# A hybrid decoder layer on eight cores: the first four weight units taken by column block, partly in plain fp32, with other transfers moved

## What was changed

Units 0 to 3 come from a new tensor `w_first`, laid out by block of the contraction: one transfer of 256 KB holds block k of all four units. TensorE goes through the blocks and within each through the four units, in four PSUM banks. Blocks 0 to 3 are multiplied in plain fp32 from the landed bytes; blocks 4 to 7 are split. x arrives in pieces of 1, 1, 2, 2 and 2 blocks, the first two issued by ScalarE. Units 4 and 5 arrive in halves. The side transfers are issued one by one after steps 13 to 19 of the 22 steps of FFN1. The first warm-up has 5 matmuls instead of 9. A Silu is run on a dummy element at the start. y is stored as 64 rows by SyncE and 4 rows by ScalarE, for each of its halves.

```diff
-WHOLE = (*range(U_K, U_POOL), U_F2 + 1)
+EARLY = 4
+NATIVE = 4
+HALVED = (EARLY, EARLY + 1)
+X_PIECES = ((0, 1), (1, 2), (2, 4), (4, 6), (6, 8))
+X_ON_ACT = 2
+WHOLE = (*range(EARLY), *range(U_K, U_POOL), U_F2 + 1)
 PARTS = UNITS - len(WHOLE)
 RING = 16
-PIECES = (4, 2, 2)
-FIRST = len(PIECES)
 SPLITS = 5
+EARLY_SLOT = SPLITS - (KD - NATIVE) * EARLY // KD
...
+SIDE_AT = 13
...
-WARM, LN2_WARM, H2_WARM = 9, 12, 4
+WARM, LN2_WARM, H2_WARM = 5, 12, 4
...
+        early = raw[:, 0:EARLY, :].rearrange("p s c -> p (s c)").rearrange("p (k c) -> p k c", k=KD)
+
+        def early_split(t, k):
+
+            at = EARLY_SLOT * D + (k - NATIVE) * EARLY * P
+            return t[:, :, :].rearrange("p s c -> p (s c)")[:, at:at + EARLY * P]
+
+        def landed(engine, u):
+
+            engine.wait_ge(w_in[u % RING], 16 * (u // RING + (u % RING >= EARLY)))
+
+        def load_x(engine, i):
+
+            k0, k1 = X_PIECES[i]
+            engine.dma_start(act[:, k0:k1, 0:T], a["x"][:, k0:k1, :]).then_inc(x_in[i], 16)
...
-            for u in range(FIRST):
-                for i in range(PIECES[u]):
-                    cols = piece(u, i)
-                    sp.dma_start(raw[:, u, cols], a["w"][u][:, cols]).then_inc(piece_in(u, i), 16)
-                    if u == 0:
-                        sp.dma_start(act[:, 2 * i:2 * i + 2, 0:T], a["x"][:, 2 * i:2 * i + 2, :]).then_inc(x_in[i], 16)
-            for u in range(FIRST, UNITS):
+            for k in range(KD):
+                for i in range(X_ON_ACT, len(X_PIECES)):
+                    if X_PIECES[i][0] == k:
+                        load_x(sp, i)
+                sp.dma_start(early[:, k, :], a["w_first"][k]).then_inc(k_in[k], 16)
+            for u in HALVED:
+                for i in range(2):
+                    cols = slice(i * HALF, (i + 1) * HALF)
+                    sp.dma_start(raw[:, u, cols], a["w"][u - EARLY][:, cols]).then_inc(w_in[u] if i else half_in[u - EARLY], 16)
+            for u in range(HALVED[-1] + 1, UNITS):
                 if u >= RING:
 
                     if u - RING in WHOLE:
-                        sp.wait_ge(unit_done, u - RING + 1)
+                        sp.wait_ge(unit_done, max(u - RING + 1, EARLY))
                     else:
                         sp.wait_ge(lo_done, split_no(u - RING) + 1)
-                sp.dma_start(raw[:, u % RING, :], a["w"][u]).then_inc(w_in[u % RING], 16)
+                sp.dma_start(raw[:, u % RING, :], a["w"][u - EARLY]).then_inc(w_in[u % RING], 16)
...
-                sp.dma_start(out["y"][:, cols], tok2[:, cols]).then_inc(stored, 16)
-            sp.wait_ge(stored, 16 * 8)
+                sp.dma_start(out["y"][0:OWN, cols], tok2[0:OWN, cols]).then_inc(stored, 16)
...
-            pool.wait_ge(unit_done, 1)
-            for dst, src in ((consts[:, :], a["consts"]), (vecs[:, :], a["vecs"]), (kctx[:, :], a["kctx"]),
-                             (vctx[:, :], a["vctx"]), (uctx[:, :, :], a["uctx"]), (grp_w[:, :, :], a["grp_w"]),
-                             (ln_rows[:, :, :].rearrange("p i d -> p (i d)"), a["ln_rows"].broadcast_to([N, 4 * D]))):
-                pool.dma_start(dst, src).then_inc(side_in, 16)
+            side = ((consts[:, :], a["consts"]), (vecs[:, :], a["vecs"]), (kctx[:, :], a["kctx"]),
+                    (vctx[:, :], a["vctx"]), (uctx[:, :, :], a["uctx"]), (grp_w[:, :, :], a["grp_w"]),
+                    (ln_rows[:, :, :].rearrange("p i d -> p (i d)"), a["ln_rows"].broadcast_to([N, 4 * D])))
             for f in range(NF):
                 pool.wait_ge(hid_hi_done, f + 1)
                 pool.tensor_tensor(hid[:, f, 1, :], prod[:, f % 2, :], hid[:, f, 0, :], ALU.subtract) \
                     .then_inc(hid_done, 1)
+                if 0 <= f - SIDE_AT < SIDE_DMAS:
+                    dst, src = side[f - SIDE_AT]
+                    pool.dma_start(dst, src).then_inc(side_in, 16)
...
+            def high_half(u, i):
+
+                cols = slice(i * HALF, (i + 1) * HALF)
+                s.wait_ge(w_in[u] if i else half_in[u - EARLY], 16)
+                s.activation(split_hi[:, split_no(u), cols], raw[:, u, cols], ACT.Copy) \
+                    .then_inc(hi_done if i else first_hi, 1)
...
+            for i in range(X_ON_ACT):
+                load_x(s, i)
+            s.wait_ge(warm, 1)
+            s.activation(table[:, 4:5], prod[:, 0, 0:1], ACT.Silu)
+            for i, (k0, k1) in enumerate(X_PIECES):
+                s.wait_ge(x_in[i], 16)
+                s.activation(x2[:, k0:k1, 0, :], act[:, k0:k1, 0:T], ACT.Copy).then_inc(x_hi_done, 1)
+                for k in range(max(k0, NATIVE), k1):
+                    s.wait_ge(k_in[k], 16)
+                    s.activation(early_split(split_hi, k), early[:, k, :], ACT.Copy).then_inc(early_hi, 1)
+            high_half(HALVED[0], 0)
+            high_half(HALVED[0], 1)
+            high_half(HALVED[1], 0)
             for u in range(UNITS):
                 if u in SPLIT_FIRST:
                     split_unit(split_no(u) + SPLITS)
                 after(u)
+                if u == 0:
+                    high_half(HALVED[1], 1)
+                elif u == EARLY - 1:
+                    for i in range(len(HALVED), SPLITS):
+                        split_unit(i)
                 if u not in WHOLE and u not in SPLIT_FIRST:
                     split_unit(split_no(u) + SPLITS)
+            for n in range(2):
+                s.wait_ge(y_done, n + 1)
+                cols = slice(n * HALF, (n + 1) * HALF)
+                s.dma_start(out["y"][OWN:N, cols], tok2[OWN:N, cols]).then_inc(stored, 16)
...
+            def early_units(names):
+
+                for name in names:
+                    begin(name)
+                for k in range(KD):
+                    for i, (k0, _) in enumerate(X_PIECES):
+                        if k == k0:
+                            pe.wait_ge(x_in[i], 16)
+                            if k >= NATIVE:
+                                pe.wait_ge(x_lo_done, i + 1)
+                    if k < NATIVE:
+                        pe.wait_ge(k_in[k], 16)
+                    else:
+                        pe.wait_ge(early_lo, k - NATIVE + 1)
+                    for u, name in enumerate(names):
+                        cols = slice(u * P, (u + 1) * P)
+                        bank = bank_of(name)
+                        both, part = psum[:, bank, 0:2 * T], psum[:, bank, 0:T]
+                        if k < NATIVE:
+                            ins = pe.matmul(part, early[:, k, cols], act[:, k, 0:T], start=k == 0, stop=False)
+                            continue
+                        hi, lo = (early_split(t, k)[:, cols] for t in (split_hi, split_lo))
+                        pe.matmul(part, lo, x2[:, k, 0, :], start=False, stop=False)
+                        if k == NATIVE:
+                            pe.matmul(part, hi, x2[:, k, 0, :], start=False, stop=False)
+                            ins = pe.matmul(psum[:, bank, T:2 * T], hi, x2[:, k, 1, :], start=False, stop=False)
+                        else:
+                            ins = pe.matmul(both, hi, x2[:, k], start=False, stop=k == KD - 1)
+                        if k == KD - 1:
+                            ins.then_inc(unit_done, 1)
...
+            up_names = [f"{'gu'[u % 2]}{u // 2}" for u in range(UP)]
+            early_units(up_names[0:EARLY])
+            pe.wait_ge(x_lo_done, len(X_PIECES))
+            for u in range(EARLY, UP):
+                begin(up_names[u])
+                column_unit(u, up_names[u], 0, lambda k: x2[:, k])
...
+    w_first = np.ascontiguousarray(weights[0:EARLY].reshape(EARLY, P, KD, P).transpose(2, 1, 0, 3).reshape(KD, P, EARLY * P))
```

More of the change, by code:

```diff
@@ L206, in program @@
         std = sb("std", [P, T])
-        table = sb("table", [P, 4])
+        table = sb("table", [P, 5])
         half = sb("half", [P, 2, T])
@@ L276, in program @@
         MAX, NEG_MAX, SINK, SUM, DEN, REC = range(6)
-        x_in = [sem(f"x_in{i}") for i in range(4)]
+        x_in = [sem(f"x_in{i}") for i in range(len(X_PIECES))]
+        k_in = [sem(f"k_in{k}") for k in range(KD)]
+        half_in = [sem(f"half_in{u}") for u in HALVED]
         w_in = [sem(f"w_in{i}") for i in range(RING)]
@@ L308, in program @@
         warm = sem("warm")
-        first_in = [sem(f"first_in{i}") for i in range(sum(PIECES) - FIRST)]
+        early_hi = sem("early_hi")
+        early_lo = sem("early_lo")
         first_hi = sem("first_hi")
@@ L450, in _ @@
                 cols = slice(n * HALF, (n + 1) * HALF)
-                sp.dma_start(out["y"][:, cols], tok2[:, cols]).then_inc(stored, 16)
-            sp.wait_ge(stored, 16 * 8)
+                sp.dma_start(out["y"][0:OWN, cols], tok2[0:OWN, cols]).then_inc(stored, 16)
+            sp.wait_ge(stored, 16 * 10)
         @block.gpsimd
@@ L472, in _ @@
                     .then_inc(hid_done, 1)
+                if 0 <= f - SIDE_AT < SIDE_DMAS:
+                    dst, src = side[f - SIDE_AT]
```

(50 more changed lines are left out.)

## The computation

```python
def swiglu(x, w1, w3, w2):
    return (jax.nn.silu(x @ w1) * (x @ w3)) @ w2
def ffn_half_step(x, w1, w3, w2, g, b):
    return layer_norm(ALPHA * x + 0.5 * swiglu(x, w1, w3, w2), g, b)
...
        hp = ffn_half_step(xp, ffn1_w1[l], ffn1_w3[l], ffn1_w2[l], ln1_g[l], ln1_b[l])
        mp, pu, pk, pv = mixer_prompt(hp, w_in[l], pool_w_grp[l], pool_scale[l], attn_sinks[l],
                                      w_pool_out[l], w_attn_out[l], w_out[l])
        hp = layer_norm(ALPHA * hp + mp, ln2_g[l], ln2_b[l])
        xp = ffn_half_step(hp, ffn2_w1[l], ffn2_w3[l], ffn2_w2[l], ln3_g[l], ln3_b[l])
```

## Where the time went without the edit

| what | before |
|---|---|
| median of 3 runs | 356.5 us (356.22 to 356.89) |
| the profiled execution: span of its slowest core, core 5 | 354.5 us |
| spans of the eight cores in it | 351.0 to 354.5 us |
| busy share PE / DVE / ACT / POOL | 94% / 78% / 65% / 12% |
| chain that ended last | PE 80%, DMA 7%, DVE 7% |
| plain fp32 matmuls of line 1210 in that chain (two records for each matmul of 200 columns) | 4.70 us for 28 records |
| `ln_rows`, 1088 KB, issue to landing | 19.7 us |
| first mean matmul behind FFN1 (line 1150) in that chain | at 175.69 us |
| the two stores of y, issued from 349.52 us | 0.92 us of issue; span ends at 354.5 us |

### Profiler output for the unedited kernel

How to read it: one execution, slowest core, us unless ns; L and a number is a source line. 1 busy time by engine, 2 the same in 40 slices (tenths; PEclk the granted TensorE clock), 3 DMA queues, 4 the chain that set the end, 5 groups by cost and what they waited for, 6 DMA issues and landing times.

```text
span 354.4 us, 5406 instructions; the slowest of 8 cores (351.0 to 354.5 us)
## 1 busy us (share of the span) xinstructions
PE 334.4 (94%) x2002; PEld 278.6 (79%) x2002; DVE 276.5 (78%) x378; ACT 228.8 (65%) x342; POOL 41.3 (12%) x64
## 2 busy tenths in 40 slices
PE   6895799999999999999999999999999999999990
PEld 5794799999999999999965656668656665686890
DVE  3552877777777765667798998999999899998954
ACT  4651966666666674436454698887498878878720
POOL 0410311111111110009100550000000000000000
PEclk9699699999999999999999999999999999999997
DMA  6999999999977877865249999999599999999900
GB/s 159 332 295 240 373 326 343 351 331 294 290 227 236 232 235 235 226 215 183 97 125 264 337 336 341 336 316 320 177 255 339 341 336 340 318 329 333 338 16 32
DMA packets 28578, 95.23 MB, mean 269 GB/s; under 512 B 3772, under 2 KB 5724, under 8 KB 28484
## 3 DMA queue, kind: packets, MB, share of 16 engines
q1 hardware_dynamic: 28104, 92.65, 82.1%
q0 software_dynamic: 448, 2.23, 2.4%
HBM read 94.26 MB, written 0.61 MB: 268 GB/s over the span
## 4 chain that ended last, share of the span: by engine, by line
PE 80%; DMA 7%; DVE 7%; SPq 2%; issue 1%; ACT 1%; DVEq 0%; ACTq 0%
PE psum L1100 24%; PE psum L1105 11%; PE psum L1106 11%; PE psum L1107 11%; PE psum L1099 11%; DMA raw<-in_w 7%; DVE split_lo L749 4%; PE psum L1118 2%; PE psum L1097 2%; PE psum L1210 2%; PE psum L1098 1%; SPq L426 1%; PE psum L1164 1%; PE psum L1143 1%; SPq L436 1%
## 5 line engine op out<-in xcount | busy, mean ns | idle before, releaser
L749 DVE TENSOR_TENSOR split_lo<-raw,split_hi 128x1024 fp32r<-128x1024 f32 x164 | 198.1, 1235 | 52.3 <-ACT split_hi L539 51.7
L539 ACT ACTIVATE split_hi<-raw 128x1024 fp32r<-128x1024 f32 x164 | 171.8, 1055 | 49.9 <-PE psum L1107 22.6
L1100 PE MATMUL psum<-x,split_hi 128*128 128x392 f32 x308 | 96.7, 373 | 0.0
L1099 PE MATMUL psum<-x,split_lo 128*128 128x196 f32 x308 | 81.2, 264 | 2.6 <-DVE x L1062 2.6
L1099 PEld LDWEIGHTS psum<-x,split_lo 128*128 128x128 f32 x308 | 61.2, 199 | 3.4 <-issue 3.4
L1100 PEld LDWEIGHTS psum<-x,split_hi 128*128 128x128 f32 x308 | 60.6, 197 | 0.0
L1105 PE MATMUL psum<-split_hi,x 128*68 128x512 f32 (+2 forms) x134 | 52.2, 389 | 0.0
L1106 PE MATMUL psum<-split_hi,x 128*68 128x512 f32 (+2 forms) x134 | 51.0, 381 | 0.0
L1107 PE MATMUL psum<-split_lo,x 128*68 128x512 f32 (+2 forms) x134 | 50.8, 379 | 0.0
L1100 PE MATMUL psum<-hid,split_hi 128*128 128x392 f32 x168 | 49.4, 362 | 0.0
L1099 PE MATMUL psum<-hid,split_lo 128*128 128x196 f32 x168 | 42.8, 255 | 0.0
(11 more groups left out here) (211 smaller groups left out, 361.9 us busy)
## 6 DMA issues: line engine op xcount, KB each, us to landing
raw<-in_w SPq DMA_DIRECT2D x171, 512.0 KB, 10.7
ln_rows<-in_ln_rows POOLq DMA_DIRECT2D x1, 1088.0 KB, 19.7
raw<-in_w SPq DMA_DIRECT2D x4, 256.0 KB, 7.2
act<-in_x SPq DMA_DIRECT2D x4, 196.0 KB, 4.7
consts<-in_consts POOLq DMA_DIRECT2D x1, 657.0 KB, 8.9
raw<-in_w SPq DMA_DIRECT2D x4, 128.0 KB, 4.2
out_y<-tok SPq DMA_DIRECT2D x2, 136.0 KB
grp_w<-in_grp_w POOLq DMA_DIRECT2D x1, 256.0 KB, 11.8
```

Of the source, the lines that this page charges most:

```text
L539: s.activation(split_hi[:, i % SPLITS], raw[:, u % RING], ACT.Copy).then_inc(hi_done, 1)
L749: v.tensor_tensor(split_lo[:, i % SPLITS], raw[:, unit_of(i) % RING], split_hi[:, i % SPLITS], ALU.subtract).then_inc(lo_done, 1)
L1099: pe.matmul(part, lo, x[:, 0, :], start=False, stop=False)
L1100: return pe.matmul(both, hi, x, start=False, stop=last)
```

## On the chip

New time over old: 0.9653, so faster.

The changed kernel takes 344.4 us (343.43 to 344.65, 4 runs), and the kernel before 356.69 us beside it. The ratio is 0.9653, with a 95% interval of 0.9627 to 0.9678: 12.4 us faster. The profiled execution's slowest core, core 7, has a span of 342.7 us, against 354.5 before; the eight cores lie within 340.5 to 342.7 us. Some executions of a kernel run in a slower state, with the cores of one die at a lower clock; the ratios here are of the others alone.

What follows compares the result with a forecast made beforehand. TensorE was taken to bound FFN1, idle only where weights are late. Stall (9 us), start (3) and store (0.5) summed to 12.5 us on core 5, counted as 11.5 for the slowest core: 345.0 us, range 341.5 to 349.5.

Steps and rivals of the forecast that it cites:

- The stall, with the reduced clock behind it: FFN1 at unit 8: with side transfers late, 7.04 us idle and 1.4 us of slower clock vanish; 9 us on core 5.
- its worst case: `ln_rows` holds TensorE near 118 us for 7 us, clock drop of 2; start gains nothing, weight stall moves: 357.5 us.
- The start: First units of FFN1: the new order by blocks lets unit 4 begin near 18 instead of near 21 us, 3 us gained.
- let the clock rise and then perhaps fall for a while: Start of FFN1: if the clock falls for a while, as to 0.67 after 7 us before, unit 4 begins near 18.
- 16 of them add under 1 us: Start of FFN1: plain fp32 matmuls cost 0.34 us against 0.29 for the split pair, so 16 add under 1 us.
- The narrower store may give 0.5 us.: End of the kernel, store of y: the narrower store may save 0.5 us of the 4 behind its issue.

## Afterwards

### Why the prediction was right in size and direction, and where its terms were off

The prediction was 345.0 us (341.5 to 349.5) and the kernel takes 344.4. The main cause is the one it named: the seven side transfers no longer run beside the weights of the first units. Moving them alone, in the kernel before, gave a ratio of 0.9808, 6.8 of the 12.4 us, and took away the stall of TensorE (3.6 to 7.0 us, ahead of the eighth or ninth weight unit) on every core, although the start was the old one; putting them back early in the changed kernel brought a stall back on every core (6.9 us in the slowest) and cost 7.7 us. Nearly all of the stall belongs to `ln_rows`, the 1088 KB transfer among the seven: with only that one moved, at most 1.4 us of it were left on any core.

Point by point:

- The stall, with the reduced clock behind it: "9 us" on core 5, "near 6.5 us" on others, some 8 in the sum. Right in mechanism, and a little large in size: 6.8 us by the times when the transfers were moved alone (7.1 us by the median core at the end of FFN1), and 7.7 us when they were put back in the changed kernel (7.3 by the median core). The term had no price for the wait that comes in its place. The prediction had that wait only in its worst case, with 7 us at 118 us. It came, at 118 to 120 us on six of eight cores, and was 1.1 us long in the slowest core and 2.1 at most, as `ln_rows` needed 10.6 to 14.0 us from issue to landing and not the 19 to 21 it had needed in the crowded start.
- The start: "unit 4 begins near 18: 3 us gained". In the median core unit 4 began at 18.0 us instead of 21.25, so the 3 us are right. The way there was in part another. The prediction let the clock rise and then perhaps fall for a while. In the changed kernel TensorE ran at its lower level from its first plain fp32 matmul up to 7.1 to 10.4 us (a record every 0.33 us, and every 0.17 behind it; two records make a matmul), and then, on seven of eight cores, stayed at the upper one. With the old start and the other edits made it leaves the lower level for good only at 10.7 us on one core and at 19.6 us on another of the same execution. The prediction also missed that part of the gain goes again: TensorE then waits up to 1.1 us for the split of unit 6. With the side transfers and the store changed and the start left as it was the kernel took 0.9785 of the time before, against 0.9653 with the start too. That is 4.7 us by the times, with some 2 us of doubt, and 2.4 us in the median core at the end of FFN1. In the slowest core of that execution part of the difference was a longer wait for `ln_rows` (2.59 us). The changed kernel with the side transfers early gives the other bound: 4.7 us for start and store together, so 3.3 for the start.
- "16 of them add under 1 us", of the plain fp32 matmuls. This was worked out at full clock, 0.34 us each against 0.29 for the pair on split parts. At the lower level, where about half of them ran, the traces have 0.65 against 0.54 us. From these figures I estimate 1.3 us for the sixteen; no run measures it alone. With two plain blocks instead of four unit 4 began as early (17.6 to 18.0 us), so it is not shown that this part helps; that kernel took 0.9716, with longer waits for `ln_rows` and a fall of the clock behind one of them.
- "The narrower store may give 0.5 us." This is the term that was furthest off: it gave 1.4 us by the times when made alone, and 1.65 us by the stretch from the end of FFN1 to the end of the span, on every core. The prediction gave no working for its 0.5 and didn't ask how many DMA engines worked behind the issue: a mean share of 0.2 with 68 rows and 0.8 to 0.9 with 64.

The parts nearly add up. The side transfers moved alone gave 6.8 us and the store alone 1.4, 8.2 together, and a kernel with both gained 7.7; the start adds 4.7 to the 12.4 measured. In the traces of the median core it is 7.1 for the side transfers and 2.4 for the start, against 9.7 together in FFN1, and 1.65 for the end. That the total was met to 0.6 us is in part luck: the store's term was 1 us too small, and the stall's was too large by 0.3 to 1.2 us.

### What to carry to other kernels

Where an engine stalls early on streamed data, look at what else the DMA engines carry in that stretch, and move all that is not needed yet to where the buffers ahead are full; then check the wait that the move creates, since it can sit just ahead of its own landing. A store at the very end whose row count has only small divisors up to 16, as the 68 rows here, is worth trying in two parts, one with a multiple of 16 rows and a rest: here it gave 1.4 us. With eight cores the slowest counts, so a change that removes an uneven stretch, as a start in which TensorE reaches its upper clock for good at 10.7 us on one core and at 19.6 us on another, may be worth more than its mean. And a clock column is to be checked against the length of one and the same matmul before it is believed.

### What the runs showed of the hardware that I had not expected

- A 1088 KB transfer of 68 rows, read many times from one source row, cost the weights beside it more than its bytes: the rate was 267 GB/s in the mean while it was under way and 188 at the lowest, and 325 GB/s in 30 to 40 us with this transfer late. By these figures I estimate 1.2 MB of lost rate over its 20.4 us, beside the 1.1 MB that it moved itself.
- The weights behind it were not delayed one by one: unit 8 was split 9.6 us after unit 7 (26.49 and 36.10 us) and the next two within 2.9 us of it. The Trainium skill, "DMA: Bandwidth & Descriptors", section "Queues, rings and completion order", says that each engine takes turns between its queues by packets; such a sharing between the weights' queue and GpSimd's fits what the trace shows, though no run here separates it from other causes.
- With the old start, TensorE leaves its lower clock for good at 10.7 us on one core and at 19.6 us on another of the same execution of one program, where both wait for the same pieces. Five of its eight cores never rose before that, and three rose at 4.8 to 7.0 us and fell again by 10.5 us.
- After a wait of 2.5 us in the midst of steady work one core's clock was 0.66 in the mean from 120 to 130 us. Another core's did not fall after a wait of 3.0 us, in another run.
- Where the trace has no record of the clock, the profile's clock column shows 1.00, even while one and the same matmul takes 0.58 us and, once the records begin, 0.36 us.
